# An encoder block on Trainium2: the last block's final norm made tile by tile, and an unread state update left out

### What does this kernel compute?

```python
def step(state, inp):                      # chunkwise retention, scanned over a sequence
    qi, ki, vi = inp
    y = einsum('bihd,bhde->bihe', qi * xi, state)
    state = state * gamma_chunk + einsum('bjhd,bjhe->bhde', ki * zeta, vi)
    return state, y
state0 = zeros((bsz, nh, dk, dv))
_, y_inter = lax.scan(step, state0, xs)    # the state after the last chunk is dropped
...
f = (silu(a_gate) * a_val) @ w_ffn_down[i]           # (tokens, 2816) @ (2816, 1024)
e = (p[i] @ w_ple[i]) * sigmoid(h @ w_ple_gate[i] + b_ple_gate[i])
h = layer_norm(DEEPNORM_ALPHA * h + f + e, ln2_g[i], ln2_b[i])    # the output
```

### What was edited?

Three things change. `sums` and `state` skip the update of the state in the second chunk (`c` = 1) of a sequence's last block (blocks 3 and 7); the state of the next sequence's first block then waits for the ScalarE copy of the state instead of for that update. In the last block, the second half of the way down goes tile by tile: all six chunks for tile 0, then for tile 1, and so on. And its final norm is made on VectorE behind each tile, with the power still on GpSimd, ScalarE's part taken into two fused steps, and the output stored by SyncE in halves of 512 columns.

```diff
@@ -345,6 +345,7 @@
         l_norm = [sem("ln%d_norm" % i) for i in range(3)]
         h_made, xb_made, xb1_made, h1_made, o_made = sem("h_made"), sem("xb_made"), sem("xb1_made"), sem("h1_made"), sem("o_made")
         b1_mul = sem("ln1_scaled")
+        e_made, e_gone = sem("end_made"), sem("end_gone")
         r_arg, r_cs = sem("rope_arg"), sem("rope_cs")
         rot_m, qk_made = sem("rot_mul"), sem("qk_made")
         sb0_made, sb1_made = sem("state_start_bf"), sem("state_mid_bf")
@@ -360,6 +361,9 @@
 
         def first(b):
             return b % 4 == 0
+
+        def last(b):
+            return b % 4 == 3
 
         def nonfirst(b):
             return sum(1 for i in range(b) if not first(i))
@@ -565,7 +569,7 @@
                 if c == 0:
                     pe.wait_ge(*P.freed(("kt", b, h)))
                     pe.wait_ge(*P.freed(("vg", b, h, 0, 3)))
-                for d in range(2):
+                for d in range(0 if c == 1 and last(b) else 2):
                     key = ("pk", b, h, c, d)
                     bk = take(key)
                     for jt in range(2):
@@ -723,6 +727,20 @@
                         conv_stats(b + 1)
                 for half in range(2):
                     keys = [("dn", b, half, tt) for tt in range(4)]
+                    if half == 1 and b == nblk - 1:
+                        W = {}
+                        for tt in range(4):
+                            for c in range(6):
+                                if tt == 0:
+                                    W[c] = chunk(b, ("dn", half, c), 4, keys[3])
+                                    pe.wait_ge(f_hid, NJ * (b + 1))
+                                if c == 0:
+                                    bk = take(keys[tt])
+                                for k in range(4 if c < 5 else 2):
+                                    j = 4 * c + k
+                                    ins = pe.matmul(bk[:], lhsT=HID[:, j, tt * 128:(tt + 1) * 128], rhs=W[c][:, k, :], start=j == 0, stop=j == NJ - 1)
+                            ins.then_inc(P.full_sem(keys[tt]), 1)
+                        break
                     for c in range(6):
                         nj = 4 if c < 5 else 2
                         used = (dn_used, 10 * b + 5 * half + c + 1) if c < 5 else keys[3]
@@ -1059,9 +1077,6 @@
                 if b + 1 < nblk:
                     conv_silu(b + 1)
                     rope(b + 1)
-            for tt in range(4):
-                normalise(2, nblk - 1, tt)
-
         @block.vector
         def _(dve):
             done = [0]
@@ -1205,12 +1220,12 @@
 
             def state(b, h, c):
                 n = 4 * b + h
-                for d in range(2):
+                for d in range(0 if c == 1 and last(b) else 2):
                     key = ("pk", b, h, c, d)
                     dve.wait_ge(*P.full(key))
                     if c == 0 and first(b):
                         if b > 0:
-                            dve.wait_ge(*P.freed(("pk", b - 1, h, 1, d)))
+                            dve.wait_ge(sb1_made, 2 * (n - 4) + d + 1)
                         dve.tensor_copy(out=SF[:, h, d, :], in_=bank(key)[:]).then_inc(P.free_sem(key), 1)
                         continue
                     if c == 1:
@@ -1450,17 +1465,30 @@
                     conv_norm(b + 1)
                     rope_arg(b + 1)
                 dn_out(b, 0)
-                dn_out(b, 1)
+                if b + 1 < nblk:
+                    dn_out(b, 1)
+            b = nblk - 1
             for tt in range(4):
-                out_stats(nblk - 1, tt)
+                dve.wait_ge(*P.freed(("dn", b, 0, tt)))
+                step(dve.bn_stats(out=lnc(2, tt, 0, 6), in_=T[:, tt, 0:512]))
+            dve.wait_ge(*gv_at("g2", b))
+            dve.wait_ge(*bv_at("b2", b))
             for tt in range(4):
-                b = nblk - 1
-                dve.wait_ge(l_norm[2], 4 * b + tt + 1)
-                dve.wait_ge(*gv_at("g2", b))
-                dve.wait_ge(*bv_at("b2", b))
-                step(tt2(T[:, tt, :], T[:, tt, :], GV[:], ALU.mult))
+                key = ("dn", b, 1, tt)
+                dve.wait_ge(*P.full(key))
+                dve.wait_ge(t_add, 8 * b + 4 + tt + 1)
+                stt(T[:, tt, 512:1024], bank(key)[:], float(1.0 / ALPHA), T[:, tt, 512:1024], ALU.mult, ALU.add).then_inc(P.free_sem(key), 1)
+                dve.wait_ge(*P.freed(key))
+                step(dve.bn_stats(out=lnc(2, tt, 6, 6), in_=T[:, tt, 512:1024]))
                 settle()
-                tt2(T[:, tt, :], T[:, tt, :], BV[:], ALU.add).then_inc(o_made, 1)
+                dve.bn_aggr(out=lnc(2, tt, 12, 2), in_=lnc(2, tt, 0, 12)).then_inc(l_var[2], 1)
+                dve.wait_ge(l_var[2], 4 * b + tt + 1)
+                step(stt(T[:, tt, :], T[:, tt, :], lnc(2, tt, 12), GV[:], ALU.subtract, ALU.mult))
+                settle()
+                dve.wait_ge(l_rs[2], 4 * b + tt + 1)
+                for half in range(2):
+                    hs = slice(half * 512, half * 512 + 512)
+                    stt(T[:, tt, hs], T[:, tt, hs], lnc(2, tt, 14), BV[:, hs], ALU.mult, ALU.add).then_inc(e_made, 1)
 
         @block.gpsimd
         def _(pool):
@@ -1661,9 +1689,7 @@
             for tt in range(4):
                 rstd(2, nblk - 1, tt)
             for tt in range(4):
-                out_store(nblk - 1, tt)
-            for tt in range(4):
-                pool.wait_ge(o_gone[tt], 16 * nblk)
+                pool.wait_ge(o_gone[tt], 16 * (nblk - 1))
 
         @block.sync
         def _(sp):
@@ -1789,6 +1815,13 @@
                         sp.wait_ge(*kept(i))
                 sz = 1024 if name[0] == "dn" and name[2] == 5 else 2048
                 sp.dma_start(out=WR[:, s, 0:sz], in_=src[:, 0:sz]).then_inc(w_full[s], 16)
+            for tt in range(4):
+                for half in range(2):
+                    r0 = (nblk - 1) * TB + tt * 128
+                    hs = slice(half * 512, half * 512 + 512)
+                    sp.wait_ge(e_made, 2 * tt + half + 1)
+                    sp.dma_start(out=out_d[r0:r0 + 128, hs], in_=T[:, tt, hs]).then_inc(e_gone, 16)
+            sp.wait_ge(e_gone, 128)
     return nc
 
 
```

### Where does the old version spend its time?

How to read it: one execution, slowest core, us unless ns; L and a number is a source line. 1 busy time by engine, 2 the same in 40 slices (tenths; PEclk the granted TensorE clock), 3 DMA queues, 4 the chain that set the end, 5 groups by cost and what they waited for, 6 DMA issues and landing times.

```text
span 3273.0 us, 52854 instructions; the slowest of 8 cores (3243.5 to 3273.0 us)
## 1 busy us (share of the span) xinstructions
PE 3019.4 (92%) x16192; PEld 1413.0 (43%) x16480; DVE 1927.5 (59%) x3173; ACT 1457.4 (45%) x2237; POOL 1123.7 (34%) x1224
## 2 busy tenths in 40 slices
PE   4688776899999999999999999999999999999796
PEld 2343333344444444444444444444444444444342
DVE  3443355663776557664677547754576637764484
ACT  4575355553453425344353425435263534534251
POOL 4133221164324533064223524165231633142231
PEclk9899898999999999999999999999999999999898
DMA  9899797856655568455565558454684567553442
GB/s 274 246 323 314 259 315 259 296 181 207 196 154 173 178 203 217 155 192 183 182 180 174 181 187 225 155 173 171 201 209 142 180 206 198 168 166 116 162 150 97
DMA packets 196834, 650.50 MB, mean 199 GB/s; under 512 B 21584, under 2 KB 58448, under 8 KB 184400
## 3 DMA queue, kind: packets, MB, share of 16 engines
q1 hardware_dynamic: 171168, 568.41, 54.8%
q0 software_dynamic: 25392, 78.69, 7.4%
HBM read 528.29 MB, written 85.46 MB: 188 GB/s over the span
## 4 chain that ended last, share of the span: by engine, by line
PE 76%; DMA 10%; DVE 4%; ACT 4%; issue 3%; SPq 1%; POOL 1%; DVEq 0%; ACTq 0%; POOLq 0%
PE PS L452 38%; PE PS L539 11%; PE PS L736 7%; PE PS L663 6%; PE PS L678 3%; DMA weights_bf<-WR 3%; DMA WR<-weights 3%; PE PS L713 3%; DMA WR<-weights_bf 2%; PE PS L591 1%; PE PS L572 1%; DMA RET<-weights 1%; SPq L1678 1%; PE PS L587 1%; ACT WR L768 1%
## 5 line engine op out<-in xcount | busy, mean ns | idle before, releaser
L452 PE MATMUL PS<-BA,WR 128*128 128x512 bf16 x3263 | 739.4, 383 | 33.6 <-DVE WR L1130 28.4
L452 PE MATMUL PS<-BB,WR 128*128 128x512 bf16 x3015 | 692.8, 383 | 26.4 <-DMA WR<-weights_bf 20.8
L1080 DVE SCALAR_TENSOR_TENSOR FR<-PS,PAR,FR 128x511 f32<-128x511 f32 x704 | 508.7, 746 | 73.3 <-ACT ZHT L1032 35.5
L452 PEld LDWEIGHTS PS<-BA,WR 128*128 128x128 bf16 x3328 | 327.6, 99 | 433.8 <-issue 50.7
L452 PEld LDWEIGHTS PS<-BB,WR 128*128 128x128 bf16 x3072 | 300.0, 99 | 382.1 <-issue 39.6
L539 PE MATMUL PS<-WR,BB 128*128 128x512 bf16 x1992 | 448.3, 381 | 11.9 <-ACT WR L768 6.2
L1477 POOL TENSOR_TENSOR RET<-FR 128x512 bf16<-128x512 f32 x176 | 224.0, 1273 | 494.2 <-ACT FR L1019 494.2
L1029 ACT ACTIVATE FR<-PS,PAR 128x512 f32<-128x512 f32 x352 | 272.9, 777 | 242.8 <-PE PS L452 218.6
L1477 POOL TENSOR_TENSOR RET<-XFS 128x512 bf16<-128x512 f32 x128 | 160.2, 1271 | 502.5 <-DVE XFS L1077 500.7
L736 PE MATMUL PS<-WR,RET 128*128 128x512 bf16 x1376 | 305.4, 379 | 14.2 <-ACT WR L768 6.6
L539 PEld LDWEIGHTS PS<-WR,BB 128*128 128x128 bf16 x2048 | 199.5, 98 | 248.9 <-issue 16.7
(11 more groups left out here) (140 smaller groups left out, 3756.0 us busy)
## 6 DMA issues: line engine op xcount, KB each, us to landing
WR<-weights_bf SPq DMA_DIRECT2D x651, 512.0 KB, 4.7
weights_bf<-WR SPq DMA_DIRECT2D x95, 512.0 KB, 15.0
WR<-weights SPq DMA_DIRECT2D x26, 1024.0 KB, 13.9
Y<-weights SPq DMA_DIRECT2D x22, 1024.0 KB, 15.3
RET<-weights SPq DMA_DIRECT2D x20, 1024.0 KB, 15.3
RET<-UM SPq DMA_DIRECT2D x128, 135.0 KB, 6.5
XFS<-UM SPq DMA_DIRECT2D x128, 135.0 KB, 5.9
h_kept<-T POOLq DMA_DIRECT2D x32, 512.0 KB, 5.2
```

Source lines behind the costliest of these rows:

```text
L452: ins = pe.matmul(out, lhsT=W[:, kt, cols], rhs=X[:, kt, :], start=kt == 0, stop=kt == 7)
L1080: return dve.scalar_tensor_tensor(out=out, in0=in0, scalar=scalar, in1=in1, op0=op0, op1=op1)
```

### What were the times without the change?

| | us |
|---|---|
| median of three timed runs | 3431.9 |
| lowest and highest of them | 3274.45, 3492.21 |
| profiled execution, its own time | 3274.55 |
| its span on the slowest core (core 2) | 3273.0 |
| spans of the other cores | 3243.5 to 3263.3 |
| busy: TensorE / VectorE / ScalarE / GpSimd | 3019.4 / 1927.5 / 1457.4 / 1123.7 |

### What happened to the run time?

The edit saved 0.57% of the run time.

The changed kernel takes 3256.24 us, the median of seven runs, and 0.9943 of the kernel before, with a 95% interval of 0.9926 to 0.996. Its profiled execution took 3254.97 us, with a span of 3253.4 us on core 0. The verdict at a bound of 2% is "no change", but the interval lies clear of 1. Executions in which one die was granted a lower clock, here one of the seven (3321.27 us), are left out of every ratio.

The account below looks back on a forecast made before the run. The prediction took TensorE to bound the kernel at its end, followed by a serial tail of norms and stores. Its terms, -11 + 2 - 7 - 1 = -17 us on 3274.55, gave 3257 us, between 3242 and 3271.

Parts of the forecast that it names:

- The overlap: Final norm: three of four tiles normed while TensorE works, 5.5 us a tile, VectorE ending about 7 us behind; 11 us gained.
- The weights: Last half of the way down: tile 0 waits for its sixth weight chunk, landing 6.2 us after request; about 2 us lost.
- The end: Output stores after the final norm: half-width stores may end 1 us sooner.
- The sums: State sums omitted in two blocks of four heads: 32 matmuls, 6.9 us of TensorE time saved, no wait replacing them.

### Why was the prediction right?

It forecast 3257 us, within 2% of before, as the sum of four terms: 11 us for norming three tiles under matmuls, 2 us lost on a wait for weights, 7 us for the omitted sums, 1 us for earlier stores. The time came to 3256.24 us, 0.9943 of before (0.9926 to 0.996). The main cause is the tile order: it lets three of four final norms run while TensorE still multiplies, and cuts the stretch from the last matmul to the span's end (the tail) from 27.3 to 13.7 us. With the old matmul order put back under the new norm, that stretch was 26.7 us again and the kernel took 0.9978 of before. The second cause is the omitted state sums, 7.0 us of TensorE. A third, which the forecast did not have, is that GpSimd's last instruction no longer stands behind the stores, 3.75 us.

| term | forecast, us | measured, us | from |
|---|---|---|---|
| from last matmul to issue of the last store | -11 | -8.7 | 18.1 to 9.35 |
| wait of tile 0 for its weights | +2 | 0 to 0.7 | idle time of TensorE, by core |
| from there to the end of the span | -1 | -4.9 | 9.24 to 4.37 |
| omitted state sums | -7 | -7.0 | 27.47 to 26.60 us a head, 8 heads |
| sum | -17 | -20.6 | tail 13.6, sums 7.0; no wait on the slowest core |

The overlap and the omitted work were right as mechanisms; three of the four terms were mis-sized. The overlap gained 2.3 us less than forecast, the wait cost up to 2 us less, and the end gained 3.9 us more. That the forecast came within 1 us of the time is luck: these errors offset each other in part, and 2.3 us of what the parts come to do not show in the time (below).

**The overlap.** The prediction put VectorE at 5.5 us a tile and 7 us behind TensorE (its own figures give 4 x 5.5 - 3 x 4.8 = 7.6). It took 5.8 us a tile and was 9.3 us behind. Counting VectorE's own steps, a tile fits under its 22 matmuls: with the power left out and a small VectorE step in its place, a tile took 4.74 us and VectorE ended 5.0 us behind TensorE. What comes on top is GpSimd's chain of three small steps, which makes the power of -1/2. Its first step takes 1.28 us in all four tiles of the changed kernel, where it starts beside VectorE's full-width step, which reads two tiles of SBUF, the on-chip memory; both engines end that stretch together (3228.84 and 3228.89 in the first tile). In the kernel before, the same step took 0.18 to 0.19 us beside VectorE's statistics in three tiles, and 1.15 us in the fourth, beside a two-input step:

```profile
3248.52 0.69 DVE L1083 BATCH_NORM_STATS2 SMALL<-T 128x6 f32<-128x512 f32 x1
3248.73 0.18 POOL L1483 TENSOR_SCALAR SMALL<-SMALL 128x1 f32<-128x1 f32 x1 [40.06 <-DVE SMALL L1086]
...
3253.26 1.23 DVE L1077 TENSOR_TENSOR T<-T,GV 128x1024 f32<-128x1024 f32 x1
3253.39 1.15 POOL L1483 TENSOR_SCALAR SMALL<-SMALL 128x1 f32<-128x1 f32 x1 [0.23 <-DVE SMALL L1086]
```

The Trainium skill, "SBUF — State Buffer", section "Who interferes with whom", says that a VectorE instruction with two SBUF inputs contends with a GpSimd instruction that reads SBUF, and calls such contention an exclusive lock; the trace agrees with these durations. The full-width step was meant to hide the chain, and the chain's first step lasts as long as it does instead. No run changes VectorE's step alone, so what the two engines do to each other rests on these durations, while the price of the whole chain is measured.

**The weights.** The prediction took a landing of 6.2 us for the last chunk. That was the median of two transfers: the first half's last chunk, which landed after 9.4 us among five larger loads, and the second half's, the one that counts, which had landed after 3.0 us already in the kernel before. Transfers issued from 3200 to 3212 us, and from 3226 to 3240, in the kernel before:

```profile
WR<-weights_bf SPq DMA_DIRECT2D x1, 256.0 KB, 9.4
...
WR<-weights_bf SPq DMA_DIRECT2D x1, 256.0 KB, 3.0
```

After the change it took 3.1 us on the slowest core, where TensorE had no gap in the second half, and 4.7 us on core 2, where it idled 0.70 us (L741 is the second half, tile by tile):

```profile
3201.45 4.48 PE L741 MATMUL PS<-WR,RET 128*128 128x512 bf16 x20
...
3206.64 14.84 PE L741 MATMUL PS<-WR,RET 128*128 128x512 bf16 x68 [0.70 <-DMA WR<-weights_bf]
```

Where there is a wait, it falls where the forecast put it, behind the 20th matmul of tile 0; only its length was off.

**The end.** This is the step that failed: of the 9.2 us between the last store's issue and the span's end, the prediction counted on 1 us from half-width stores and put what else lies there at nothing. In the kernel before, the store landed 2.9 us after its issue, and 6.0 us of the 9.2 were the closing drain of GpSimd (a `DRAIN` instruction, from 3266.8 to 3272.8 us), which stood behind the landing because GpSimd waited for its own stores. The change hands the stores to SyncE, so the drain starts 3.7 us ahead of the landing instead. With GpSimd made to wait for them again, the tail grew from 13.7 to 17.5 us: 3.75 us of the 4.9 are the drain's new place. The 1 us for the stores was about right by itself; the last store's row before and after:

```profile
out<-T POOLq DMA_DIRECT2D x1, 512.0 KB, 2.9
...
out<-T SPq DMA_DIRECT2D x2, 256.0 KB, 2.0
```

**The sums.** 32 matmuls at 0.217 us were forecast as 6.9 us; 7.0 were found, with no wait in their place. With the update put back the kernel took 0.9966 of before, median 3260.99 us.

The time moved by 18.3 us (3274.55 to 3256.24), the parts come to 20.6, and the interval (0.9926 to 0.996 of before) leaves room for 13 to 24. The two profiled executions can be compared part by part. The span of the slowest core fell by 19.6 us (3273.0 to 3253.4): 13.6 us less in the tail, 9.9 us less from the start of the second block's retention to the last matmul (5.8 in the mean of the cores), and 3.9 us more before that start (659.0 to 662.9 us). The change doesn't alter what comes before it, and cores differ there by up to 22 us: they begin at 636.6 to 659.0 us in the execution before and at 644.6 to 662.9 in the one after. The means, 646.2 and 653.1 us, differ by more than the 2.3 us missing; in the other traced kernels they lie between 647.4 and 650.7. We put this down to chance, without a run that shows it.

### What carries over to other kernels?

A tail that works through its steps for all tiles in turn can go under the last matmuls if the last product is finished tile by tile; what is left is one tile's chain plus what the vector engine lags, so first make a tile's whole chain, other engines' waits included, shorter than its matmuls. Look at which engine's last instruction ends the span, closing drains included, and let the engine with the long drain finish first. An update that nobody reads cost its full matmul time here, where TensorE had no gaps.

### What did the runs show of the hardware?

GpSimd's closing drain took 5.7 to 6.0 us behind its last waits or small steps, SyncE's 7 to 130 ns and VectorE's 0.9 to 1.4 us; where a transfer was GpSimd's last work, with the power left out, its drain took 10.5 to 11.5 us. What it waits for stays open; in the kernel before it took up the last 6 us of the span but 0.2. A GpSimd step on one element per partition took 1.28 us where it started beside a two-input VectorE step of 1.28 us, and 0.18 us beside VectorE's statistics.
